# Feed-forward input slabs multiplied unsplit in fp32, in column tiles of TensorE

## The chip, the cores and the metric

The kernel runs on the 8 cores of one Trainium2 chip. Every core works on its own 64 of the 512 prompt tokens and on one of the 8 decode samples, and no core waits for another. The time is device microseconds of the slowest core; lower is better. Each core has TensorE (PE in the rows; PEld is its weight load), VectorE (DVE), ScalarE (ACT), GpSimd (POOL) and SyncE (SP), which here only issues DMAs. TensorE runs at 2.4 GHz or, where the granted clock of a row is 0.50, at 1.2 GHz.

## The reference, cut to what matters

One decoder layer: a projection, dilated-window attention beside RWKV-7 time mixing, an output projection, a LayerNorm, a gated feed-forward with a causal convolution over three tokens, and a second LayerNorm.

```python
h, ... = token_mixer(...)                      # attention heads beside RWKV heads, then @ w_out
x1 = layer_norm(ALPHA * x + h, ln1_g, ln1_b)
hu = x1 @ w_ffn_in                             # (tokens, 1024) @ (1024, 2 * 2816)
gate_pre, up = hu[..., :D_FF], hu[..., D_FF:]
ext = concatenate([conv_prev, gate_pre])       # two earlier rows of the gate
c = conv(ext, conv_w) + conv_b                 # depthwise, three taps
f = (silu(c) * up) @ w_ffn_out                 # (tokens, 2816) @ (2816, 1024)
y = layer_norm(ALPHA * x1 + f, ln2_g, ln2_b)
```

All inputs and results are fp32.

## The kernel before

`layer` writes one program per engine by hand, in program order; semaphores are the only order between engines. Each core handles 67 token columns in the late part: 2 halo tokens of its left neighbour (for the convolution), 64 of its own (`OWN`) and the decode sample (`NC` = 67, `HALO` = 2, `OT` = 66).

The weights of the late part come as 19 slabs of 128 x 4096 fp32 (2 MB; the last is half): slabs 0 and 1 are w_out, 2 to 12 (`L_FF` on, `N_FF` = 11) w_ffn_in, each with 256 gate and 256 up columns for all 8 contraction tiles, and 13 to 18 (`L_DOWN` on, `N_DOWN` = 6) w_ffn_out. Slabs 1 to 18 use a ring of five places (`raw` three, `raw_late`, `raw_last`); SyncE issues slab l once TensorE has used slab l - 5 (`slab_used`).

A product of precision fp32 is made of three fast products. ScalarE writes the rounded high half of a slab (`slab_high`, into a ring of three, `s_hi`), VectorE the remainder over the raw slab (`slab_low`, names `slab_lows`, `late_low`, `last_low`), and TensorE multiplies high by high, high by low and low by high (`half_product`), 512 columns at a time.

The feed-forward runs over i = 0 to 10. TensorE does `ff_product(i)` (24 matmuls into bank i % 2) and then `ff_turn(i - 1)`, the transposes that bring channels onto partitions. ScalarE copies the product (`ff_copy`), does `ff_silu` and the high half of h (`ff_high`). VectorE does `ff_conv(i - 1)`, one `slab_low`, `ff_low(i - 2)` and `ff_gate(i - 1)`. Then TensorE multiplies h with the six slabs of w_ffn_out; the last transposes, `ff_turn(10)`, stand between the first and the second of these slabs. `norm(1)` and the store of y follow.

Ahead of that lies the end of the RWKV chain. `wave_end(1)` makes the last wave's terms (`nu_later`, `xf`), `chain_u(3)` (`s`, `wt`) the last block's, then y is summed in four banks, from the state (`rfm`, `s`), the values (`kr`, `vtok`) and the corrections (`br`, `nu`); group norm (`yy`, `jtmp`), w_out (slab 0 with the attention half, `mix_hi` and `first_high`), then slab 1, and `norm(0)` give x1. `keep_clock` issues matmuls whose result nobody reads; four of 128 x 512 stand ahead of the transposes of x1 (`WARM_LN`). Line 1665 is the helper that issues every matmul, line 1118 the one for VectorE's two-input operations, so rows are told apart by their names.

Of the kernel before, what the change touches and what calls it, by code (L numbers as in the profile page):

```python
# [15 lines left out]
P = 128  # L16
# [77 lines left out]
WARM_START, WARM_LN = 5, 4  # L94
# [45 lines left out]
def layer(nc, a):  # L140
# [139 lines left out]
    x1_hi = sb(r2c, "x1_hi", [P, KT, NC], F32R)  # L280
    x1_lo = sb(r2c, "x1_lo", [P, KT, NC], F32R)
    cstate = sb(r2c, "cstate", [P, FT, 2])
    lst = sb(r2c, "lst", [NC, 8])
    hu = sb(r2c, "hu", [NC, 2, AW])
# [33 lines left out]
    with ExitStack() as before:  # L318
        jshift = sb(before, "jshift", [P, CC, NJ - 1])
    kr = sb(perm, "kr", [P, 2, 4 * OT])  # L320
    with ExitStack() as before:
        kown = sb(before, "kown", [P, CC, NC])
# [6 lines left out]
    zq = hu[:, :, :].rearrange("p a f -> p (a f)")  # L329
# [16 lines left out]
    def wait_landed(engine, l):  # L346
        k = (l - 1) % RING if l else RING
        engine.wait_ge(slab_landed[k], 16 * ((l - 1) // RING + 1) if l else 16)

# [24 lines left out]
    def pair_banks(k, p=slice(0, P)):  # L374

        return banks[p, 2 * k:2 * k + 2, 0:4 * HD]

# [334 lines left out]
    def _(ac):  # L712
# [315 lines left out]
        def slab_high(l):  # L1028
            n = slab_size(l)
            wait_landed(ac, l)  # L1030
            if l > HIGH:
# [24 lines left out]

        ac.wait_ge(nu_ready, NB)
        slab_high(2)

        ac.wait_ge(state_ready, NB)  # L1060
        slab_high(3)
        norm(0)
        for k in range(2):
            ac.wait_ge(x1t_ps, k + 1)
            ac.activation(x1_hi[:, 4 * k:4 * k + 4, :], banks[:, 4 + k, 0:4 * NC].rearrange("p (c t) -> p c t", c=4),
                          ACT.Copy).then_inc(x1_split, 1)
            own(x1_split)
        slab_high(4)

        def ff_copy(i):  # L1070
# [4 lines left out]
            ac.activation(hu[:, i % 2, :], banks[0:NC, i % 2, :], ACT.Copy, scale=par[0:NC, COL["halo"]:COL["halo"] + 1])\  # L1075
# [13 lines left out]
        for i in range(N_FF):  # L1089
            ff_copy(i)  # L1090
            slab_high(L_FF + HIGH + i)
# [4 lines left out]
        slab_high(L_DOWN + HIGH)  # L1096
        ff_high(N_FF - 2)
        ff_silu(N_FF - 1)
        slab_high(L_DOWN + HIGH + 1)
        ff_high(N_FF - 1)  # L1100
        for l in range(L_DOWN + HIGH + 2, N_LATE):
# [5 lines left out]
    def _(ve):  # L1107
# [438 lines left out]
        def slab_low(l):  # L1546
            n = slab_size(l)
            ve.wait_ge(slab_hi, l + 2)
# [40 lines left out]
        slab_low(2)  # L1589
        ve.wait_ge(xo_landed, 32)  # L1590
        norm(0, xo)
        for k in range(2):
            ve.wait_ge(x1_split, k + 1)
            tt(x1_lo[:, 4 * k:4 * k + 4, :], banks[:, 4 + k, 0:4 * NC].rearrange("p (c t) -> p c t", c=4),
               x1_hi[:, 4 * k:4 * k + 4, :].bitcast(F32), ALU.subtract).then_inc(x1_low, 1)
        slab_low(3)
        slab_low(4)

        def ff_conv(i):

            ve.wait_ge(hut_ps, i + 1)
            g = banks[:, 4 + i % 2, 0:2 * NC].rearrange("p (f t) -> p f t", f=2)
            f = slice(2 * i, 2 * i + 2)

            ve.tensor_copy(gbuf[:, f, 0:OT], g[:, :, 0:OT])  # L1605
# [779 lines left out]
```

## Time and profile before

| | |
|---|---|
| time, median of 3 runs | 421.46 us (420.42 to 422.05) |
| time of the profiled execution | 419.71 us |
| its span, slowest core (core 0) | 417.9 us |
| spans of the 8 cores | 411.3 to 417.9 us |
| busy: PE, DVE, ACT | 387.1, 304.2, 213.0 us |
| HBM read | 60.46 MB |

The rows come from core 0 of this one execution unless they say core 5. The span begins with the first and ends with the last instruction of a core. A matmul's row gives its start and an end that is modelled: in a series the distance of the starts counts, and some 0.17 to 0.2 us at the end of the series are its way through the array. An fp32 matmul appears as two matmul records, one in the fast format (the halves) as one. Of the form 128\*64 in such a row, the first number is the rows and the second the columns of the array that the matmul uses.

### The profile page before, as it was taken

The numbers are of one execution on the slowest core, as the hardware profiler recorded it, in microseconds if no ns is written. First come the engines' busy times: TensorE is split into PE (matmuls) and PEld (weight loads), VectorE is DVE, ScalarE is ACT, GpSimd is POOL, SyncE is SP. The second block draws the span as 40 slices with busy tenths as digits, with TensorE's granted clock in tenths as the row PEclk, the third lists the DMA queues.
The fourth block names the chain that finished last, engine by engine and source line by source line (L and its number), as shares of the span: only waits on it lengthen the run. The fifth ranks groups of instructions, "written<-read, shape, count | busy, mean of one in ns | idle before, by whom it ended". The sixth has DMA issues, their size and how long they took to land. (4 is left out here: it accounts for less than half of the span.)

```text
span 417.9 us, 9127 instructions; the slowest of 8 cores (411.3 to 417.9 us)
## 1 busy us (share of the span) xinstructions
PE 387.1 (93%) x3916; PEld 310.3 (74%) x3916; DVE 304.2 (73%) x482; ACT 213.0 (51%) x262; POOL 14.9 (4%) x13
## 2 busy tenths in 40 slices
PE   7899999999999998999999999899989999898893
PEld 3799999999999886776888788886446655454451
DVE  2668963899762544896555867836997999999974
ACT  4487445463353445244243324464358868686731
POOL 0000000000000230000000000000100000000400
PEclk9999999999999999999999999658989999999998
DMA  7882144432110510010000039963938999999000
GB/s 215 291 249 102 53 158 157 148 122 84 52 52 3 166 30 16 15 29 16 13 3 2 16 129 350 331 202 83 293 136 267 360 339 332 342 351 349 37 6 25
DMA packets 11141, 61.90 MB, mean 148 GB/s; under 512 B 2774, under 2 KB 3186, under 8 KB 8156
## 3 DMA queue, kind: packets, MB, share of 16 engines
q1 hardware_dynamic: 11100, 61.31, 44.5%
q8 instruction: 31, 0.51, 0.5%
q14 instruction: 10, 0.08, 0.1%
HBM read 60.46 MB, written 0.85 MB: 147 GB/s over the span
## 5 line engine op out<-in xcount | busy, mean ns | idle before, releaser
L1665 PE MATMUL banks<-x_lo,w_hi 128*128 128x258 f32 x272 | 76.7, 284 | 1.4 <-DVE x_lo L1118 1.4
L1665 PE MATMUL banks<-x_hi,w_hi 128*128 128x258 f32 x272 | 76.6, 289 | 1.1 <-ACT x_hi L810 1.1
L1665 PE MATMUL banks<-x_hi,w_lo 128*128 128x258 f32 x272 | 76.6, 283 | 0.0
L1665 PEld LDWEIGHTS banks<-x_hi,w_hi 128*128 128x128 f32 x272 | 50.6, 189 | 4.0 <-issue 2.3
L1665 PEld LDWEIGHTS banks<-x_lo,w_hi 128*128 128x128 f32 x272 | 51.4, 189 | 2.1 <-DVE x_lo L1118 1.2
L1665 PEld LDWEIGHTS banks<-x_hi,w_lo 128*128 128x128 f32 x272 | 51.3, 189 | 0.0
L1118 DVE TENSOR_TENSOR slab_lows<-raw,s_hi 128x4096 fp32r<-128x4096 f32 (+1 forms) x12 | 50.8, 4243 | 0.0
L1033 ACT ACTIVATE s_hi<-raw 128x4096 fp32r<-128x4096 f32 (+1 forms) x12 | 41.7, 3486 | 0.4
L1665 PE MATMUL banks<-s_hi,x_hi 128*67 128x512 f32 x88 | 35.6, 405 | 0.0
L1665 PE MATMUL banks<-s_hi,x_lo 128*67 128x512 f32 x88 | 34.0, 397 | 0.0
L719 ACT ACTIVATE w_hi<-w_raw 128x1024 fp32r<-128x1024 f32 x17 | 18.0, 1061 | 28.3 <-DMA w_raw<-in_w 28.2
L1118 DVE TENSOR_TENSOR pp<-banks,cst 128x512 f32<-128x512 f32 x28 | 17.8, 685 | 16.8 <-PE banks L1665 16.6
L1665 PEld LDWEIGHTS banks<-xt,pp 64*64 64x64 f32 x704 | 23.3, 135 | 7.1 <-DVE pp L1118 5.2
L1118 DVE TENSOR_TENSOR w_lo<-w_raw,w_hi 128x1024 fp32r<-128x1024 f32 x17 | 20.7, 1225 | 9.1 <-ACT w_hi L719 8.6
L1665 PE MATMUL banks<-xt,pp 64*64 64x64 f32 x704 | 25.0, 220 | 0.2 <-DVE pp L1118 0.2
L953 ACT ACTIVATE xx<-banks 128x512 f32<-128x512 f32 x24 | 14.3, 597 | 18.6 <-PE banks L1917 18.1
L1665 PE MATMUL banks<-slab_lows,x_hi 128*67 128x512 f32 x56 | 22.8, 408 | 0.0
L1665 PE MATMUL banks<-xx,at 64*64 64x64 f32 x640 | 16.1, 224 | 4.7 <-ACT xx L953 4.7
L1665 PEld LDWEIGHTS banks<-xx,at 64*64 64x64 f32 x640 | 14.7, 134 | 7.1 <-ACT xx L953 7.1
L1665 PE MATMUL banks<-s_hi,h_hi 128*67 128x512 f32 x44 | 17.4, 396 | 1.2 <-ACT s_hi L1033 1.2
L1665 PEld LDWEIGHTS banks<-s_hi,x_lo 128*67 128x67 f32 x88 | 12.4, 141 | 7.7 <-issue 0.6
L1665 PEld LDWEIGHTS banks<-s_hi,x_hi 128*67 128x67 f32 x88 | 12.3, 140 | 7.6 <-issue 0.4
(339 smaller groups left out, 767.1 us busy)
## 6 DMA issues: line engine op xcount, KB each, us to landing
raw<-in_late SPq DMA_DIRECT2D x11, 2048.0 KB, 13.6
w_raw<-in_w SPq DMA_DIRECT2D x17, 512.0 KB, 3.4
raw_late<-in_late SPq DMA_DIRECT2D x3, 2048.0 KB, 13.0
raw_last<-in_late SPq DMA_DIRECT2D x3, 2048.0 KB, 12.5
own_raw<-in_w_qr SPq DMA_DIRECT2D x3, 1024.0 KB, 5.6
x_raw<-in_x SPq DMA_DIRECT2D x4, 516.0 KB, 8.8
first_float<-in_late SPq DMA_DIRECT2D x1, 2048.0 KB, 8.7
abias<-in_abias SPq DMA_DIRECT2D x8, 132.0 KB
```

Source lines behind the costliest of these rows:

```text
L719: ac.activation(w_hi[:, s % W_RING, :], w_raw[:, s % W_RING, :], ACT.Copy).then_inc(w_hi_ready, 1)
L953: ac.activation(xx[:, k, :].rearrange("p (b t) -> p b t", b=2), pair_banks(k), ACT.Copy).then_inc(x_ready, 1)
L1033: ac.activation(slab_high_half(l)[:, 0:n], slab_raw(l)[:, 0:n], ACT.Copy).then_inc(slab_hi, 1)
L1118: return ve.tensor_tensor(out, a0, a1, op)
L1665: return pe.matmul(out, l, r, start=start, stop=stop)
```

## The change

The w_ffn_in slabs (2 to 12) are no longer split into halves. x1, transposed, stays fp32 (`x1t`) and is multiplied with the raw slab. For each of 8 contraction tiles the 64 own tokens are the stationary side of two matmuls over 256 columns, gate columns into partitions 0 to 63 of the bank and up columns into 64 to 127. The three other tokens (2 halo, 1 sample) lie in `extra`, padded with zeros to 32 columns, and are the stationary side of four matmuls over 128 columns, each with a quarter of the bank's partitions. The transposes are three of 128 x 128 in place of four of 67 tokens; the halo's factor is applied in `extra`; `ff_conv` has two more small copies (`parts`, `ext`).

`split_count` counts the splits that remain, of slabs 0, 1 and 13 to 17. On ScalarE `slab_high(13)` and `slab_high(14)` stand in rounds 9 and 10 of the loop and the others behind it. On VectorE `slab_low(13)` stands in round 10 behind `ff_gate(9)`, the others behind `ff_gate(10)`. The last slab, 18, is multiplied unsplit in fp32 with `hh`. `slab_low(2)` ahead of `norm(0)` gives way to a memset of `extra`.

Around y: three `keep_clock` matmuls of 256 columns ahead of `wave_end(1)`; the eight (`kr`, `vtok`) matmuls ahead of `chain_u(3)`, the four (`rfm`, `s`) in a row behind it; four matmuls of slab 0 between the two of the group norm; six instead of four `keep_clock` matmuls ahead of x1's transposes.

```diff
-WARM_START, WARM_LN = 5, 4
+WARM_START, WARM_LN, WARM_CHAIN = 5, 6, 3
+GATE = 2 * P
+EXTRA = 32
+AT_EXTRA = 2 * P
+LAST = N_LATE - 1
...
+    def split_count(l):
+        return l + 2 if l < L_FF else l - N_FF + 2
...
         for i in range(N_FF):
             ff_copy(i)
-            slab_high(L_FF + HIGH + i)
             if i:
                 ff_silu(i - 1)
             if i >= 2:
                 ff_high(i - 2)
-        slab_high(L_DOWN + HIGH)
+            if i >= N_FF - 2:
+                slab_high(L_DOWN + i - (N_FF - 2))
         ff_high(N_FF - 2)
         ff_silu(N_FF - 1)
...
+        for l in range(L_DOWN + 2, LAST):
             slab_high(l)
...
-        slab_low(2)
+        link(ve.memset(extra[:, :, :], 0.0))
         ve.wait_ge(xo_landed, 32)
         norm(0, xo)
...
         def ff_product(i):
-            slab_ready(L_FF + i)
+            l = L_FF + i
+            wait_landed(pe, l)
             if i >= 2:
                 pe.wait_ge(hu_copied, i - 1)
...
+            for k in range(KT):
+                if i == 0 and k in (0, 4):
+                    pe.wait_ge(x1_split, k // 4 + 1)
+                for m in range(2):
+                    x = slice(k * AW + GATE * m, k * AW + GATE * (m + 1))
+                    mm(banks[rows(m), i % 2, 0:GATE], x1t[:, k, HALO:OT], slab_raw(l)[:, x], k == 0, k == KT - 1)
+            for k in range(KT):
+                if i == 0 and k in (0, 4):
+                    pe.wait_ge(x1_low, 2 * (k // 4) + 2)
+                for b in range(4):
+                    x = slice(k * AW + P * b, k * AW + P * (b + 1))
+                    ins = mm(banks[EXTRA * b:EXTRA * (b + 1), i % 2, quarter(2)], extra[:, k, :], slab_raw(l)[:, x], k == 0, k == KT - 1)
             ins.then_inc(slab_used, 1)
```

On TensorE at the end of the RWKV chain, before:

```order
L1665 MATMUL banks<-nu_later,xf 128x64 x8
L1665 MATMUL banks<-s,wt 128x128 [waits wt_ready,state_ready]
L1665 MATMUL banks<-s,wt 128x128 x3
L1665 MATMUL banks<-rfm,s 128x66
L1665 MATMUL banks<-kr,vtok 64x66 x2
...
L1665 MATMUL banks<-br,nu 64x66 [waits nu_ready]
```

and after:

```order
L1671 MATMUL banks<-nu_later,xf 128x64 x8
L1671 MATMUL banks<-kr,vtok 64x66 x8
L1671 MATMUL banks<-s,wt 128x128 [waits wt_ready,state_ready]
L1671 MATMUL banks<-s,wt 128x128 x3
L1671 MATMUL banks<-rfm,s 128x66 x4
L1671 MATMUL banks<-br,nu 64x66 [waits nu_ready]
```

The eight value matmuls moved ahead of the last block's product, and full-width and half-width matmuls no longer take turns.

On VectorE from the last but one block of the feed-forward loop to `norm(1)`, before (the gate products `hh` of blocks 9 and 10 are the first and the second here):

```order
L1118 TENSOR_TENSOR hh<-conv,banks 128x2x64 [waits h_lo_ready,h_hi_ready,silu_ready]
L1118 TENSOR_TENSOR hh<-conv,banks 128x2 [waits dve_chain]
L1605 COPY gbuf<-banks 128x2x66 [waits hut_ps,hh_ready]
...
L1121 SCALAR_TENSOR_TENSOR conv<-gbuf,par,conv 128x67 [waits dve_chain] x4
L1118 TENSOR_TENSOR slab_lows<-raw,s_hi 128x4096 [waits slab_hi]
L1118 TENSOR_TENSOR h_lo<-hh,h_hi 128x134 [waits h_hi_ready]
L1118 TENSOR_TENSOR hh<-conv,banks 128x2x64 [waits h_lo_ready,h_hi_ready,silu_ready]
L1118 TENSOR_TENSOR hh<-conv,banks 128x2 [waits dve_chain]
L1118 TENSOR_TENSOR slab_lows<-raw,s_hi 128x4096 [waits slab_hi,hh_ready]
L1118 TENSOR_TENSOR h_lo<-hh,h_hi 128x134 [waits h_hi_ready]
L1118 TENSOR_TENSOR slab_lows<-raw,s_hi 128x2048 [waits slab_hi]
```

and after:

```order
L1124 TENSOR_TENSOR hh<-conv,ext 128x2 [waits dve_chain]
L1124 TENSOR_TENSOR slab_lows<-raw,s_hi 128x4096 [waits slab_hi,hh_ready]
L1611 COPY gbuf<-banks 128x2x64 [waits hut_ps]
...
L1127 SCALAR_TENSOR_TENSOR conv<-gbuf,par,conv 128x67 [waits dve_chain] x4
L1124 TENSOR_TENSOR h_lo<-hh,h_hi 128x134 [waits h_hi_ready]
L1124 TENSOR_TENSOR hh<-conv,banks 128x2x64 [waits h_lo_ready,h_hi_ready,silu_ready]
L1124 TENSOR_TENSOR hh<-conv,ext 128x2 [waits dve_chain]
L1124 TENSOR_TENSOR late_low<-raw_late,s_hi 128x4096 [waits slab_hi,hh_ready]
L1124 TENSOR_TENSOR last_low<-raw_last,s_hi 128x4096 [waits slab_hi]
L1124 TENSOR_TENSOR slab_lows<-raw,s_hi 128x4096 [waits slab_hi] x2
```

Before, the remainders made here were those of slabs 16, 17 and 18; those of 13, 14 and 15 stood in earlier rounds of the loop. After, they are those of slabs 13, 14, 15, 16 and 17.

On TensorE at the same place, after (the rounds of the loop, slab 13, the last transposes, slab 14; in the rows left out, slab 13's other matmuls):

```order
L1671 MATMUL banks<-raw,x1t 64x256 [waits hu_copied,slab_landed1]
L1671 MATMUL banks<-raw,x1t 64x256 x15
L1671 MATMUL banks<-raw,extra 32x128 x32
L2264 MATMUL banks<-cst,hu 128x128 [waits hh_ready,hu_copied]
L2264 MATMUL banks<-cst,hu 128x128 x2
L1671 MATMUL banks<-s_hi,h_hi 67x512 [waits h_lo_ready,slab_lo,slab_hi]
...
L2264 MATMUL banks<-cst,hu 128x128 [waits hh_ready,hu_copied]
L2264 MATMUL banks<-cst,hu 128x128 x2
L1671 MATMUL banks<-s_hi,h_hi 67x512 [waits h_lo_ready,slab_lo,slab_hi]
```

The order of these blocks is that of before; what the waits on `slab_lo` stand for in VectorE's order is what moved.

## Rows read from the trace of the kernel before

**Rows 1.** Spans and mean granted clock of the cores.
```profile
core 0: 417.9 us, clock 0.968
core 5: 411.3 us, clock 0.988
```

**Rows 2.** Chain of waits: start us, us, what.
```profile
291.89 5.87 DVE slab_lows L1118 x2
...
396.96 14.03 PE banks L1665 x60
```

**Rows 3.** Windows: us, busy of PE, PEld, DVE, ACT, POOL (instructions), clock, DMA share, GB/s.
```profile
265.20:285.70 20.50, 19.08 (x112) 17.66 (x113) 9.24 (x15) 7.30 (x7) 0.00 (x0) 0.50 0.62 209
306.00:309.60 3.60, 3.60 (x10) 1.95 (x10) 3.47 (x3) 3.57 (x2) 0.00 (x0) 0.53 0.08 32
322.00:391.00 69.00, 62.71 (x296) 36.75 (x295) 66.75 (x121) 51.07 (x41) 0.00 (x0) 1.00 0.95 326
```

**Rows 4.** VectorE's groups, 322 to 391 us: count | busy us, mean ns | idle.
```profile
L1118 DVE TENSOR_TENSOR slab_lows<-raw,s_hi 128x4096 fp32r<-128x4096 f32 x6 | 26.5, 4419 | 0.0
L1121 DVE SCALAR_TENSOR_TENSOR conv<-gbuf,par,conv 128x67 f32<-128x67 f32 x40 | 8.8, 281 | 0.0
L1616 DVE TENSOR_SCALAR conv<-gbuf,par 128x67 f32<-128x67 f32 x20 | 5.4, 312 | 0.4
L1118 DVE TENSOR_TENSOR hh<-conv,banks 128x128 f32<-128x128 f32 (+1 forms) x20 | 4.5, 223 | 1.5
L1605 DVE COPY gbuf<-banks 128x132 f32<-128x132 f32 x11 | 3.2, 295 | 0.3
L1118 DVE TENSOR_TENSOR h_lo<-hh,h_hi 128x134 fp32r<-128x134 f32 x9 | 2.6, 291 | 0.0
```

**Rows 5.** ScalarE's groups in the same stretch.
```profile
L1033 ACT ACTIVATE s_hi<-raw 128x4096 fp32r<-128x4096 f32 x7 | 25.4, 3632 | 0.3
L1086 ACT ACTIVATE h_hi<-hh 128x134 fp32r<-128x134 f32 x10 | 3.2, 317 | 1.1 <-DVE hh L1118 0.8
L1081 ACT ACTIVATE conv<-conv 128x134 f32<-128x134 f32 x10 | 3.2, 317 | 16.2 <-DVE conv L1121 16.2
```

**Rows 6.** Timeline of TensorE, core 0: start us, us, operation [idle before].
```profile
54.14 1.07 PE L1665 MATMUL banks<-ksq,cst 128*32 128x258 f32 x8
...
186.92 1.61 PE L1665 MATMUL banks<-xx,at 64*64 64x64 f32 x64 [0.31 <-ACT xx L953]
...
256.10 2.08 PE L1665 MATMUL banks<-xt,pp 64*64 64x64 f32 x64
...
259.11 1.04 PE L1917 MATMUL banks<-cst,xt 128*128 128x128 f32 x8
```

**Rows 7.** Timeline of TensorE, core 0, from 266.6 us, at the half clock.
```profile
266.62 3.68 PE L1665 MATMUL banks<-nu_later,xf 128*128 128x64 f32 x16 [1.51 <-DVE xf L1424]
270.23 1.98 PE L1665 MATMUL banks<-xf,kktok 128*64 128x128 f32 x16
...
284.00 1.96 PE L1665 MATMUL banks<-nu,btok_later 128*128 128x128 f32 x8
285.80 0.62 PE L1665 MATMUL banks<-yy,cst 128*128 128x268 f32 x2
```

**Rows 8.** The same place on core 5, at the full clock.
```profile
267.02 2.32 PE L1665 MATMUL banks<-nu_later,xf 128*128 128x64 f32 x16 [1.57 <-DVE xf L1424]
...
275.74 0.44 PE L1665 MATMUL banks<-rfm,s 128*128 128x66 f32 x2
...
276.37 0.44 PE L1665 MATMUL banks<-rfm,s 128*128 128x66 f32 x2
...
277.54 0.64 PE L1665 MATMUL banks<-br,nu 128*64 128x66 f32 x16
278.11 1.16 PE L1665 MATMUL banks<-nu,btok_later 128*128 128x128 f32 x8
279.11 0.62 PE L1665 MATMUL banks<-yy,cst 128*128 128x268 f32 x2
```

**Rows 9.** Timeline of core 0 around the first LayerNorm, TensorE and VectorE.
```profile
296.62 2.01 PE L1665 MATMUL banks<-slab_lows,mix_hi 128*67 128x512 f32 x8
298.47 3.60 PE L1665 MATMUL banks<-cst 128*128 128x512 f32 x8
301.11 0.68 DVE L1572 SCALAR_TENSOR_TENSOR z<-xo,banks 67x512 f32<-67x512 f32 x1
304.75 0.46 PE L2230 MATMUL banks<-cst,x 67*128 67x67 f32 x4 [2.68 <-DVE x L1121]
305.84 0.42 PE L1665 MATMUL banks<-s_hi,x_hi 128*67 128x512 f32 x1
```

**Rows 10.** A window of core 5 in the chain; columns as in rows 3.
```profile
268.50:272.00 3.50, 3.50 (x25) 3.05 (x25) 2.52 (x2) 1.22 (x3) 0.00 (x0) 0.51 1.10 337
```

## What the change does to the time, predicted from the rows above

> **What bounds the kernel now.** The reader begins with the page's busy line (PE 387.1 of 417.9 us): TensorE is hardly idle, but that is an average. The chain of waits says what ends last where: from 291.89 us on it runs mostly over VectorE's remainder passes, and only its end is one series of 60 matmuls on TensorE [rows 2]. VectorE's groups from 322 to 391 us, ten rounds of the feed-forward, bear that out: 66.75 of 69.0 us busy [rows 3], so 6.9 us a round. Of a round, 4.4 us are one remainder pass, 0.88 and 0.54 the convolution, 0.45 the gate, 0.3 the copy, 0.26 the low half of h [rows 4]. TensorE is busy for 62.71 us of the same stretch and has slack. The DMA moves 326 GB/s there, one 2.1 MB slab in 6.4 us; its share of 0.95 is also near its end.
>
> The clock comes next. Core 0 multiplies at 1.2 GHz for 20.5 us from 265.2 us on [rows 3], in the RWKV chain's end. From the first `nu_later` matmul to `yy` it takes 19.2 us (266.62 to 285.80) [rows 7], core 5 12.1 us (267.02 to 279.11) [rows 8], and their spans differ by about as much, 6.6 us [rows 1]. The time is that of the slowest core, so this stretch counts in full.
>
> Last the first LayerNorm: the product ends at about 298.5, but VectorE begins its second half at 301.11 us, behind a remainder pass; x1's transposes start at 304.75, the feed-forward at 305.84 [rows 9]. From there to TensorE's last matmul (396.96 + 14.03 = 410.99 [rows 2]) are 105.15 us, and 6.9 us follow that the change leaves alone. The report adds 1.8 us to the span (419.71), and the median of the runs lies 1.75 us above that execution.
>
> **A round of the feed-forward.** It loses 24 fast matmuls of 0.23 us (60 take 14.03 less 0.17 [rows 2]), 5.5 us, one ScalarE pass of 3.63 and one VectorE pass of 4.42 us [rows 4, 5]. Its new matmuls are fp32 in two pieces each. An fp32 piece of 512 columns is 0.43 us apart from the next: 8 pieces in 3.60 [rows 9]; so 256 columns are 0.215 and 128 columns 0.108. Do the column tiles run side by side? At the half clock, pieces of 128 columns take (1.96 - 0.2) / 8 = 0.22 us at full width and (1.98 - 0.25) / 16 = 0.108 us in the 64-column form [rows 7]: two at a time, at no loss. Two 32-column groups do too: 8 pieces of 258 columns in 1.07 us, where one after another they need 8 x 0.215 = 1.72 [rows 6]. Four groups over all rows are in no row. The nearest: 64 pieces on two tiles of 64 x 64 take 2.08 us, and 64 on four such tiles, two of them at a time in its order, 1.61 [rows 6]; this is only possible if more than two run at once where the groups change. So four at once is what I take, with two at once as the other end.
>
> Own tokens: 8 tiles x 2 pieces x 0.217 = 3.5 us. Others: 8 x 2 x 0.11 = 1.75 us, or 3.5 if only two run. Transposes: 3 x (1.04 - 0.17) / 8 = 0.33 us [rows 6]. Changing between full and half width costs too: on core 5 one turn of (`rfm`, `s`) and (`kr`, `vtok`) takes 276.37 - 275.74 = 0.63 us, of which two full pieces are 0.24 (8 take 0.95) and two pairs 0.14 (8 pairs take 0.57) [rows 8]; 0.25 is left for two changes. A round has three, 0.4 us. Sum: 6.0 us on TensorE (5.8 to 7.8).
>
> The Trainium skill (TensorE: Matmul & The Clock Gate, "Measured speedup vs the span model") gives three column tiles a speedup of 2.38 and four row tiles 3.07, so not the full count. As an estimate from that page the other tokens' part would be 4 / 3.1 times 1.75 = 2.25 us and the round 6.5 us. The pairs above lose nothing in a series, so I keep 6.0 us; the other is a rival below.
>
> VectorE then needs 0.55 us for four copies (0.3 for the large, three small ones), 1.4, 0.45 and 0.26, with the silu between some 3.4 us; ScalarE less. A slab is issued four rounds, 24 us, ahead of its use; at 6.4 us a slab the DMA falls back by 0.4 us a round, 4 us in all: it stays hidden. TensorE sets the pace, and 11 rounds take 65.6 us (the first has no transposes). At 6.9 us they took ten more before, but in them VectorE also made the remainders of slabs 13 to 15.
>
> **The seam to w_ffn_out.** This is the term that decides. TensorE ends the transposes `ff_turn(9)` at 65.6 us after the start of the feed-forward and then wants slab 13 in halves. VectorE's order has `slab_low(13)` in round 10 behind `ff_conv(9)`, which needs those transposes: 0.2 to the start, convolution 1.9, silu 0.32, high half of h 0.32 [rows 5], low half 0.26, gate 0.5, remainder 4.34: 7.9 us, in which TensorE has nothing. VectorE's idle 2.6 us of each earlier round hold no remainder pass. Then slab 13: 24 x 0.23 = 5.5 us, and `ff_turn(10)`, 0.33, stands behind it. `slab_low(14)` is queued behind `ff_conv(10)`, `ff_low(9)` and `ff_gate(10)`, and these need `ff_turn(10)`: 0.2 + 1.9 + 0.3 + 0.5 + 4.34 and hand-overs = 7.4 us, TensorE idle again. From there VectorE makes slabs 15, 16 and 17 faster (4.4 us) than TensorE uses them (5.5 us). So: 65.6 + 7.9 + 5.5 + 0.3 + 7.4 + 4 x 5.5 + 3.4 (slab 18, unsplit: 8 fp32 pieces of 0.43) = 112.1 us against 105.15, +7.0.
>
> What the two idle stretches do to the clock: before, TensorE was idle for 2.68 us ahead of 304.75 [rows 9], and the stretch from 306.0 us ran at 1.2 GHz: 10 matmuls in 3.6 us instead of 15.7 [rows 3], 1.3 to 1.6 us lost. Two stretches of nearly 8 us each should bring it to 1.2 GHz twice. At 1.6 to 3.2 us a time I take 2.4, +4.8 us in all, with 0 and 6.4 as ends. The skill's rule on the same page ("HAM oscillation — how this bites in real kernels") is that each wait for data that lets the array fall idle makes the next burst start at the half clock; by it the sum is 116.9 us, without it 112.1.
>
> **The way to x1.** Without `slab_low(2)` VectorE starts the second half of z when the product is there, 2.5 us earlier. But the six `keep_clock` matmuls take 6 x 0.86 = 5.1 us from 298.5, to 303.6, and the transposes stand behind them: -1.2 us (ends: -2.5 and 0). The matmuls between those of the group norm fill a gap of about 0.5 us that is then bounded by `slab_low(1)`. Around y, seven changes of width become three (0.125 us each), and (`rfm`, `s`) runs while VectorE makes `nu`; but eight matmuls now stand in front of `chain_u(3)`: -0.4 us (ends -1.1 and +0.7).
>
> **The clock in the chain.** Three fp32 matmuls of 256 columns, 6 x 0.215 = 1.3 us, stand where TensorE waits 1.51 us [rows 7], so they are free at 2.4 GHz and cost 1.1 us at 1.2 GHz. They are the densest work there. If they shorten core 0's half-clock stretch to that of core 5, its 7.1 us go; since the clock had fallen at 265.2, before they start, not all of it will. I take 5 less 1 = -4 us (ends -8.8, if the 3.4 us at 1.2 GHz that core 5 had [rows 10] go as well, and +1).
>
> **Sum.** -1.2 - 0.4 - 4 + 7.0 + 4.8 = +6.2 us on the profiled 419.7: 425.9, and 427.7 as a median of runs.
>
> **Rivals.**
> - TensorE stays at 2.4 GHz throughout, in the chain and over the two waits. For it: core 5 was at the half clock for only 3.5 us of the chain [rows 10]. Against it: waits of 7.9 and 7.4 us are longer than any of before. It takes away 4.8 more in the chain and 4.8 behind the waits: 418.1 us, faster than before. It decides once the clock gives back over 8.4 us of the sum.
> - Four column groups run at 3.1 / 4 of the full count: 11 x 0.5 us more, 433 us. For it the page above; against it the pairs.
> - Only two groups run at once: 11 x 1.75 = 19.3 us more, 447 us. For it: no row shows four groups in a series; against it the 1.61 us of 64 pieces.
> - VectorE keeps its 6.9 us a round: 11 x 0.9 = 10 us more, 437.6 us; no remainder pass is left in its first ten rounds.
>
> **How the numbers follow.** My forecast 0.70 (its own range 422 to 431.5), the full clock 0.10, the page's rate 0.11, two groups 0.07, others 0.02. Predicted 427.5 us. The range, 419.5 to 434.5, leaves out the two groups and half of the full clock. This kernel's runs tell a change of 0.5% (2.1 us) from none: under 419.35 faster, over 423.6 slower. Faster 0.09 (most of the full clock), same 0.13 (its rest and the low end of mine), slower 0.78.
>
> **What would show it.** Right: rounds of 6.0 us with VectorE idle for about 2.6 us in each; PE waiting twice for a VectorE pass over a slab, 7.9 us ahead of slab 13 and 7.4 us ahead of slab 14, and a granted clock of 0.5 behind each; transposes of x1 starting straight behind `keep_clock`; 32 `extra` matmuls (64 pieces) in 1.9 us; cores closer together than 6.6 us. Wrong: `extra` at 3.5 us, a round over 6.5 us, a DMA landing ending TensorE's waits, or w_ffn_out starting without a wait.

## The result and the profile after

The changed kernel takes 434.26 us, median of 4 runs (425.18 to 469.21), against 421.24 us for the kernel before; the ratio is 1.0131 (95% interval 1.0073 to 1.0189). In three of these four runs some cores had a lower clock and stand apart, so the median is high, and this ratio and those below leave such runs out; here it is made of three runs of 425 to 428 us, one of the four and two more. On another chip, beside the experiments below, the kernel took 427.85 us, ratio 1.0169 (1.0131 to 1.0208). So the change costs 5.5 to 7 us.

Two cores of the profiled execution, 0 and 6, are as short as any; rows of after come from core 0. Spans and mean clock (answering to [rows 1]):

```profile
core 0: 421.4 us, clock 0.977
core 1: 430.7 us, clock 0.945
core 6: 420.3 us, clock 0.975
```

The page's line of busy time, us and share of the span, for its slowest core:

```profile
PE 394.8 (92%) x4703; PEld 324.2 (75%) x4703; DVE 257.0 (60%) x494; ACT 168.4 (39%) x249; POOL 10.3 (2%) x13
```

VectorE went from 304.2 to 257.0 busy us and ScalarE from 213.0 to 168.4, as the removed passes should do. TensorE's rise from 387.1 to 394.8 is mostly that of this one core, which had 23.9 us at 1.2 GHz in the chain; in the run beside the experiments it is 388.2. The last round of the feed-forward, the timeline of TensorE (start, us, operation):

```profile
356.31 3.67 PE L1671 MATMUL banks<-raw,x1t 128*64 128x256 f32 x32
359.91 1.95 PE L1671 MATMUL banks<-raw,extra 128*32 128x128 f32 x64
361.80 0.55 PE L2264 MATMUL banks<-cst,hu 128*128 128x128 f32 x3
```

The slabs start 5.97 us apart: 3.60 for the own tokens, 1.89 for the others, 0.48 for the transposes, each with its change of width. Windows of the feed-forward and of the seam, the place where w_ffn_in ends and w_ffn_out begins (columns as in rows 3):

```profile
297.10:362.50 65.40, 65.22 (x1086) 46.37 (x1086) 23.54 (x121) 15.22 (x30) 0.00 (x0) 1.00 0.90 307
362.50:371.00 8.50, 0.05 (x1) 0.08 (x2) 7.00 (x14) 5.08 (x6) 0.00 (x0) 0.79 1.01 342
371.00:378.00 7.00, 7.00 (x24) 4.03 (x25) 0.00 (x0) 0.00 (x0) 0.00 (x0) 0.76 0.55 190
386.00:391.00 5.00, 5.00 (x12) 2.72 (x13) 5.00 (x2) 2.00 (x1) 0.00 (x0) 0.50 0.00 0
```

In [rows 3] VectorE was busy for 66.75 of 69.0 us; here it is for 23.54 of 65.40, and TensorE has no gap in eleven rounds. Then come the two waits. What TensorE waited for from 297 to 415 us (us in total, times, longest), and VectorE's timeline over them:

```profile
PE banks L1671 <- issue: 16.0, 2, 8.6
```

```profile
362.82 0.29 DVE L1611 COPY gbuf<-banks 128x128 f32<-128x128 f32 x1 [2.76 <-PE banks L2264]
...
365.47 0.30 DVE L1124 TENSOR_TENSOR h_lo<-hh,h_hi 128x134 fp32r<-128x134 f32 x1 [0.79 <-ACT h_hi L1094]
365.90 0.29 DVE L1124 TENSOR_TENSOR hh<-conv,banks 128x128 f32<-128x128 f32 x1
366.23 0.16 DVE L1124 TENSOR_TENSOR hh<-conv,ext 128x2 f32<-128x2 f32 x1
366.43 4.42 DVE L1124 TENSOR_TENSOR slab_lows<-raw,s_hi 128x4096 fp32r<-128x4096 f32 x1
378.56 0.29 DVE L1611 COPY gbuf<-banks 128x128 f32<-128x128 f32 x1 [7.71 <-PE banks L2264]
...
381.39 4.43 DVE L1124 TENSOR_TENSOR late_low<-raw_late,s_hi 128x4096 fp32r<-128x4096 f32 x1
```

And the chain of waits at the first of them (start us, us, what):

```profile
365.47 3.63 ACT s_hi L1047
369.10 1.85 issue
370.95 7.25 PE banks L1671 x24
```

This is a place where the chain misleads. It names a ScalarE pass and then 1.85 us of "issue". That pass makes the high half of slab 14, not 13, and had long ended. VectorE's rows tell more: `slab_low(13)` runs from 366.43 to 370.85, and TensorE starts at 370.95. Between the two waits VectorE is idle for 7.71 us, for `ff_turn(10)`, while TensorE multiplies slab 13 at a granted clock that averages 0.76; 24 matmuls take 7.25 us where 5.5 would do. The clock is 0.79 already in the window of the wait itself, so the half clock begins inside the wait, and only part of a stretch falls on work. Behind the second wait the clock is 0.50 again.

The end of the chain and the way to x1, the same core, which had the full clock there (answering to [rows 7] and [rows 9]):

```profile
266.64 1.56 PE L1671 MATMUL banks<-cst 128*128 128x256 f32 x6
268.31 2.00 PE L1671 MATMUL banks<-nu_later,xf 128*128 128x64 f32 x16
...
278.35 0.62 PE L1671 MATMUL banks<-yy,cst 128*128 128x268 f32 x2
...
290.93 5.31 PE L1671 MATMUL banks<-cst 128*128 128x512 f32 x12
296.08 0.66 PE L2235 MATMUL banks<-cst,x 67*128 67x67 f32 x8
297.12 3.24 PE L1671 MATMUL banks<-raw,x1t 128*64 128x256 f32 x28 [0.39 <-ACT x1t L1074]
```

From `xf` to `yy` it is 10.0 us, from `yy` to the feed-forward 18.8.

In four stages, for the slowest core of the profiled execution of each kernel (both core 0; for after the run beside the experiments). "xf" is the start of the first `nu_later` matmul, "yy" of the first `yy` one, T0 of the feed-forward's first, "end" the end of TensorE's last:

| us | before | after | difference |
|---|---|---|---|
| start to xf | 266.6 | 271.5 | +4.9 |
| xf to yy | 19.2 | 10.8 | -8.4 |
| yy to T0 | 20.0 | 18.8 | -1.2 |
| T0 to end | 105.1 | 117.7 | +12.6 |
| end to the span's end | 7.0 | 7.2 | +0.2 |
| span | 417.9 | 425.9 | +8.0 |

The slowest core before is the one with the longest half-clock stretch in the chain; after, one whose xf came late, with a stretch of 6.8 us that began ahead of it. Over all eight cores the means are: xf at 267.7 before and 268.9 after, xf to yy 14.6 and 10.1, T0 to end 105.0 and 117.2.

### The profile page after: what moved, and what is told of

It is laid out like the page before. It is cut to its first block, busy times and chain, and to the rows that moved or that the text cites. A ratio compares the mean times of both kernels' runs of the same rounds, so it can differ in the third digit from the quotient of the medians.

```text
span 430.7 us, 10700 instructions; the slowest of 8 cores (420.3 to 430.7 us)
## 1 busy us (share of the span) xinstructions
PE 394.8 (92%) x4703; PEld 324.2 (75%) x4703; DVE 257.0 (60%) x494; ACT 168.4 (39%) x249; POOL 10.3 (2%) x13
## 4 chain that ended last, share of the span: by engine, by line
PE 85%; ACT 6%; DVE 4%; issue 2%; DMA 2%; SPq 0%; ACTq 0%; DVEq 0%
PE banks L1671 80%; ACT xx L967 2%; ACT s_hi L1047 2%; DMA x_raw<-in_x 2%; PE banks L2264 1%; PE banks L1920 1%; PE banks L1881 1%; DVE slab_lows L1124 1%; PE banks L1975 1%; DVE jtmp L1561 0%; PE banks L1787 0%; DVE off L1408 0%; DVE conv L1127 0%; DVE z L1127 0%; ACT L915 0%
## 5 line engine op out<-in xcount | busy, mean ns | idle before, releaser
L1671 PE MATMUL banks<-x_hi,w_lo 128*128 128x258 f32 x272 | 77.5, 286 | 0.0
L1671 PE MATMUL banks<-s_hi,h_hi 128*67 128x512 f32 x40 | 17.6, 440 | 16.0 <-issue 16.0
L1671 PEld LDWEIGHTS banks<-xt,pp 64*64 64x64 f32 x704 | 24.2, 137 | 7.1 <-DVE pp L1124 5.2
L1611 DVE COPY gbuf<-banks 128x128 f32<-128x128 f32 x11 | 3.2, 292 | 40.1 <-PE banks L2264 40.1
L1671 PE MATMUL banks<-xt,pp 64*64 64x64 f32 x704 | 25.9, 222 | 0.2 <-DVE pp L1124 0.2
L1671 PE MATMUL banks<-raw,x1t 128*64 128x256 f32 x224 | 25.7, 382 | 0.4 <-ACT x1t L1074 0.4
L1671 PEld LDWEIGHTS banks<-raw,x1t 128*64 128x64 f32 x224 | 15.9, 137 | 8.2 <-issue 1.5
L1671 PEld LDWEIGHTS banks<-s_hi,h_hi 128*67 128x67 f32 x40 | 6.1, 154 | 20.7 <-issue 17.8
L1124 DVE TENSOR_TENSOR slab_lows<-raw,s_hi 128x4096 fp32r<-128x4096 f32 x4 | 17.7, 4422 | 3.4 <-ACT s_hi L1047 3.4
L1083 ACT ACTIVATE hu<-banks 128x384 f32<-128x384 f32 x11 | 5.4, 489 | 32.5 <-PE banks L1671 30.5
L1671 PE MATMUL banks<-s_hi,h_lo 128*67 128x512 f32 x40 | 17.3, 433 | 0.0
```

Source lines behind the costliest of these rows:

```text
L1083: ac.activation(hu[:, i % 2, 0:AT_EXTRA + P], banks[:, i % 2, 0:AT_EXTRA + P], ACT.Copy)\
L1124: return ve.tensor_tensor(out, a0, a1, op)
L1611: ve.tensor_copy(gbuf[:, f, HALO:OT], g[:, :, 0:OWN])
L1671: return pe.matmul(out, l, r, start=start, stop=stop)
```

## Experiments

Theory: the rounds are 6.0 us and leave VectorE time; the loss is two waits that VectorE's order of work makes, and the half clock behind them; the gain is the keep_clock matmuls in the chain. Rivals: the DMA stands behind the waits, the half clock costs nothing, the gain in the chain comes from the order around y.

### The changed kernel again

No edit; the measure for the others.

> The changed kernel, unchanged, as the measure for the three runs beside it on the same chip. Every theory: about 425 to 428 us where the run is undisturbed, ratio to the kernel before 1.01; TensorE idle 8.6 us ahead of slab 13 and 7.4 us ahead of slab 14, 117 us from the feed-forward's first matmul to TensorE's last.

427.85 us, ratio 1.0169 (1.0131 to 1.0208). Waits of 8.6 and 7.4 us on all eight cores; T0 to end 116.7 to 117.9 us. The spans of the cores lie 5.3 to 8.1 us apart in the five runs that the ratio is made of.

### The second wait alone

```diff
-            if j == 1:
+            if j == 0:
                 ff_turn(N_FF - 1)
```

> Only ff_turn(10) moves, from behind slab 13 to ahead of it. Theory (the second wait is VectorE's queue, convolution 10 and what follows, started only by ff_turn(10)): convolution 10 then runs beside slab 13's product, slab_low(14) ends while or shortly after TensorE is on slab 13, the wait of 7.4 us ahead of slab 14 shrinks to 1 to 2 us, its half-clock stretch goes with it, and the kernel is 6 to 8 us faster than the changed one (418 to 421 us), about equal to the kernel before. Rival (TensorE waits ahead of slab 14 for ScalarE's high half or for the slab to land, and VectorE is only the last by a little): the wait shrinks by under 2 us. Rival on the clock (the wait ahead of slab 13 alone brings on the whole price): the second half-clock stretch stays, and only 5 to 6 us are gained.

418.49 us, ratio to before 0.9921 (0.9885 to 0.9956): 10 us less than the changed kernel, more than expected. T0 to end is 106.9 us in the median of the cores, 10.2 less. TensorE's row of slab 13, VectorE's next copy, and the window from the start of slab 14 on:

```profile
371.75 0.66 PE L1671 MATMUL banks<-s_hi,h_hi 128*67 128x512 f32 x1 [7.21 <-issue]
```

```profile
371.57 0.28 DVE L1611 COPY gbuf<-banks 128x128 f32<-128x128 f32 x1
...
374.38 4.43 DVE L1124 TENSOR_TENSOR late_low<-raw_late,s_hi 128x4096 fp32r<-128x4096 f32 x1
```

```profile
378.50:405.00 26.50, 26.24 (x107) 14.21 (x105) 14.32 (x7) 8.75 (x4) 0.00 (x0) 1.00 0.12 43
```

VectorE goes from `slab_low(13)` straight into convolution 10, and `slab_low(14)` is done at 378.8; slab 14 starts at 378.91. That is the whole second wait gone with TensorE's order alone, so ScalarE's high half or a landing did not stand behind it. I had written 1 to 2 us left of the second wait: at the full clock slab 13 would have ended 1.5 us earlier and TensorE would have waited for just that. It was at the half clock there, so the slower product and the wait lie on top of each other, and by these rows the half clock behind the first wait costs nothing any more. The second half-clock stretch went with its wait. The rival of one price for the whole seam falls.

### Both waits

```diff
             ff_copy(i)
+            if i == N_FF - 2:
+                slab_high(L_DOWN + 1)
+            if i == N_FF - 1:
+                slab_high(L_DOWN + 2)
+                ff_high(N_FF - 3)
+                slab_high(L_DOWN + 3)
             if i:
                 ff_silu(i - 1)
-            if i >= 2:
+            if 2 <= i < N_FF - 1:
                 ff_high(i - 2)
-            if i >= N_FF - 2:
-                slab_high(L_DOWN + i - (N_FF - 2))
+            if i == N_FF - 3:
+                slab_high(L_DOWN)
         ff_high(N_FF - 2)
+        slab_high(L_DOWN + 4)
         ff_silu(N_FF - 1)
-        for l in range(L_DOWN + 2, LAST):
-            slab_high(l)
...
-        for i in range(N_FF):
-            if i:
-                ff_conv(i - 1)
+        for i in range(1, N_FF - 2):
+            ff_conv(i - 1)
             if i >= 2:
                 ff_low(i - 2)
-            if i:
-                ff_gate(i - 1)
-            if i == N_FF - 1:
-                slab_low(L_DOWN)
+            ff_gate(i - 1)
+        slab_low(L_DOWN)
+        ff_conv(N_FF - 3)
+        ff_low(N_FF - 4)
+        ff_gate(N_FF - 3)
+        slab_low(L_DOWN + 1)
+        slab_low(L_DOWN + 2)
+        ff_conv(N_FF - 2)
+        ff_low(N_FF - 3)
+        ff_gate(N_FF - 2)
+        slab_low(L_DOWN + 3)
+        ff_low(N_FF - 2)
+        slab_low(L_DOWN + 4)
         ff_conv(N_FF - 1)
-        ff_low(N_FF - 2)
         ff_gate(N_FF - 1)
-        for l in range(L_DOWN + 1, LAST):
-            slab_low(l)
```

The first part is ScalarE's order (`slab_high(13)` now ends round 8, `slab_high(17)` stands behind `ff_high(9)`), the second VectorE's.

> TensorE's order is unchanged. ScalarE and VectorE make the halves of slabs 13 to 17 inside rounds 8 to 10 and ahead of convolution 10, in the idle time of each round. Theory (the order at the seam is all that is wrong; a round of 6.0 us with VectorE busy 3.4 has room for the passes): both waits fall below 2 us, no half-clock stretch behind them, 97 to 101 us from the feed-forward's first matmul to TensorE's last in place of 117, time 406 to 410 us, ratio to the kernel before 0.965 to 0.975. Rival 1 (the passes do not fit: a pass of 4.4 us in front of a convolution delays the gate products, which TensorE's later transposes need): rounds 9 and 10 grow from 6.0 to 7 to 8 us, 103 to 106 us in all, 412 to 415 us. Rival 2 (the DMA is next: TensorE reaches slab 14 some 15 us sooner than now and the slabs land too late): TensorE waits on a landing in slabs 15 to 18, 108 us or more, over 417 us.

410.77 us (407.44 to 415.69), ratio 0.973 (0.9682 to 0.9779): 17 us below the changed kernel and 10 below the one before. On core 0:

```profile
355.32 4.43 DVE L1129 TENSOR_TENSOR slab_lows<-raw,s_hi 128x4096 fp32r<-128x4096 f32 x1 [2.80 <-ACT s_hi L1047]
```

```profile
358.35 1.95 PE L1681 MATMUL banks<-raw,extra 128*32 128x128 f32 x64
360.23 0.55 PE L2274 MATMUL banks<-cst,hu 128*128 128x128 f32 x3
...
367.73 0.42 PE L1681 MATMUL banks<-s_hi,h_hi 128*67 128x512 f32 x1 [1.09 <-ACT s_hi L1047]
```

```profile
348.78 3.67 PE L1681 MATMUL banks<-raw,x1t 128*64 128x256 f32 x32
...
354.74 3.67 PE L1681 MATMUL banks<-raw,x1t 128*64 128x256 f32 x32
```

```profile
357.46 3.62 ACT L1047 ACTIVATE s_hi<-raw_late 128x4096 fp32r<-128x4096 f32 x1 [1.86 <-DMA raw_late<-in_late]
363.21 4.42 DVE L1129 TENSOR_TENSOR late_low<-raw_late,s_hi 128x4096 fp32r<-128x4096 f32 x1
```

The pass over slab 13 is done at 359.7 us, before the last transposes (those of `ff_turn(9)`), slab 13 is multiplied without a wait, and the only wait left, 1.09 us, is ahead of slab 14. The slabs of w_ffn_in still start 5.96 us apart, so the rival that the passes do not fit into the rounds falls. T0 to end is 98.3 us on four cores and at most 100.4. The row of the wait names ScalarE, but what ends it on core 0 is VectorE: its pass over slab 14 runs to 367.63 and TensorE starts at 367.73. ScalarE had waited 1.86 us for slab 14 to land; that reaches nobody here, since VectorE comes to its own pass only at 363.21, straight behind the gate products. On core 3 a landing does count:

```profile
356.03 3.62 ACT L1047 ACTIVATE s_hi<-raw 128x4096 fp32r<-128x4096 f32 x1 [1.84 <-DMA raw<-in_late]
359.75 4.43 DVE L1129 TENSOR_TENSOR slab_lows<-raw,s_hi 128x4096 fp32r<-128x4096 f32 x1 [4.61 <-ACT s_hi L1047]
364.28 0.41 PE L1681 MATMUL banks<-s_hi,h_hi 128*67 128x512 f32 x1 [0.88 <-issue]
372.17 0.41 PE L1681 MATMUL banks<-s_hi,h_hi 128*67 128x512 f32 x1 [1.85 <-ACT s_hi L1047]
```

Slab 13 lands 1.84 us late for ScalarE, so its remainder ends at 364.18, after the transposes, and TensorE waits 0.88 us ahead of slab 13 and 1.85 ahead of slab 14; T0 to end is 100.4. That is the DMA rival at a small part of its price. The median stands a little over the expected 406 to 410: core 7 of the profiled run had 13.7 us at 1.2 GHz in the chain, and was 6 us behind the next.

### TensorE kept busy through the waits

```diff
+            if j < 2:
+                keep_clock(9 - j, cst[:, 0:512])
             if l < LAST:
                 slab_ready(l)
```

> Nine matmuls of 128 x 512 in fp32 whose result nobody reads stand ahead of slab 13's wait, eight ahead of slab 14's (7.8 and 6.9 us at the full clock), so TensorE works where it idled and nothing else moves. Theory (the half clock behind each wait costs 4.5 to 5 us in all): granted clock 1.0 through the seam, 112.5 us in place of 117, 4 to 5 us faster than the changed kernel. Rival (the half clock there costs nothing, since VectorE's passes over slabs 15 to 17 set the pace behind the waits): the clock is 1.0 and the time changes by under 1 us. Rival (the clock falls for another cause, such as the VectorE and ScalarE passes beside it): the half clock stays, and the filling costs 0 to 1 us.

422.75 us, ratio 1.0041 (1.001 to 1.0072), 5 us less than the changed kernel. T0 to end is 113.1 us on seven of the cores and 113.5 on the eighth (117.1 in the median without the filling): 4.0 us. Windows of core 1, over the first wait and from there to the end:

```profile
363.00:371.50 8.50, 7.63 (x19) 3.16 (x18) 7.00 (x14) 5.06 (x6) 0.00 (x0) 1.00 1.00 336
371.50:411.00 39.50, 38.66 (x147) 20.61 (x147) 20.99 (x20) 12.57 (x6) 0.41 (x2) 1.00 0.19 64
```

Work that nobody needs, put where TensorE idled, makes the kernel faster. The clock is 1.00 beside the same VectorE and ScalarE passes, so they are not what lowered it. Both rivals fall. The waits themselves stay, and with them 8 of the 12 us.

### The four column groups

```diff
-                    ins = mm(banks[EXTRA * b:EXTRA * (b + 1), i % 2, quarter(2)], extra[:, k, :], slab_raw(l)[:, x], k == 0, k == KT - 1)
+                    ins = mm(banks[0:EXTRA, i % 2, quarter(2)], extra[:, k, :], slab_raw(l)[:, x], k == 0 and b == 0, k == KT - 1 and b == 3)
```

All four quarters are summed in one place, so the values of the halo and sample tokens are left out.

> In every round the 32 matmuls of the three other tokens all go into partitions 0 to 31, so they use one group of 32 columns of the array; this leaves out the placing of the four quarters, and the values of the halo and sample tokens are not computed. Theory (four groups run at once, and each group alone takes 0.107 us for 128 columns): 64 pieces take about 64 x 0.108 = 6.9 us in place of 1.95, a round 11 us, the kernel some 52 us slower, minus what the seam's first wait then hides. Rival (the pieces are held by their issue and by the loading of weights, not by the columns, so groups do not matter): they stay at about 2 us. Rival (groups overlap only through the array's length): 2.5 to 4 us.

```profile
300.04 7.17 PE L1671 MATMUL banks<-raw,extra 128*32 128x128 f32 x64
```

7.17 us in place of 1.95; less the 0.17 us at the end of a series, 7.00 against 1.78, a factor of 3.9. The kernel took 503 us; its slowest cores are 4 and 5, whose granted clock was 0.81 for 134 us. Cores 0 to 3, with a mean clock of 0.97 to 0.98, span 476.5 to 480.4 us, about 57 more than in the changed kernel. The issue of a piece is not what holds them, and groups do not merely overlap in part: four run at once, at nearly the full rate.

### The keep_clock matmuls in the chain, taken away

```diff
-            if w:
-                pe.wait_ge(amix_lo, 1)
-                keep_clock(WARM_CHAIN, cst[:, 0:256])
```

> The changed kernel without the three keep_clock matmuls ahead of wave_end(1). Theory (they shorten the half-clock stretch in the chain, but come after it has begun): cores again have stretches of 3.4 to 20 us at 1.2 GHz from about 266 us, as all eight cores of the kernel before had, where seven of eight cores of the changed kernel, in the run beside the others, had 3.4 us or none; from nu_later's first matmul to yy 12 to 15 us in the mean of the cores in place of 10.4, and the kernel is 2 to 4 us slower than the changed one (430 to 432 us). Rival 1 (the clock there recovered because of the new order around y, which comes later, or by itself): the stretches are as short as with them, the first nu_later matmul starts 0 to 1.3 us earlier, the time is the same or up to 1.3 us less. Rival 2 (the wait for the low half of the attention result, which stands ahead of them, holds the chain up): 1 to 3 us faster.

433.26 us, ratio 1.0302 (1.0273 to 1.033), 5.4 us slower than the changed kernel, which was measured on another chip. xf to yy is 11.6 to 18.5 us, mean 15.5 (with them 10.1 in the run beside the experiments, 11.5 in the profile of the section before), and every core has a stretch at 1.2 GHz of 3.4 to over 20 us. Windows from 264 to 284 us, columns as in rows 3; without the three matmuls cores 0 and 3:

```profile
264.00:284.00 20.00, 18.45 (x134) 17.42 (x132) 11.88 (x16) 10.43 (x11) 0.00 (x0) 0.59 0.86 294
...
264.00:284.00 20.00, 19.46 (x142) 18.33 (x143) 11.02 (x15) 9.32 (x9) 0.00 (x0) 0.57 0.74 245
```

and with them core 4 of the changed kernel's second profile, one of its four cores without a stretch there:

```profile
264.00:284.00 20.00, 19.85 (x177) 16.14 (x175) 16.75 (x25) 9.97 (x11) 0.00 (x0) 1.00 0.94 289
```

A clock of 0.59 and 134 matmuls against 1.00 and 177 in the same 20 us.

### The same matmuls in the kernel before

```diff
+            if w:
+                pe.wait_ge(amix_lo, 1)
+                keep_clock(3, cst[:, 0:256])
             pe.wait_ge(xt_ready, 2 * (NLEV - 1) * (w + 1) - 1)
```

> The kernel before with one part of the change alone: the three keep_clock matmuls of 256 columns ahead of wave_end(1). Theory (they are worth in this kernel what they were worth in the changed one, where without them all eight cores had half-clock stretches of 3.4 to 20.5 us in the chain): the stretches shrink to 6.8 us or none on at least six cores, from nu_later's first matmul to yy 10.7 to 11.4 us in place of 12.3 to 19.4, and the time falls by 4 to 6 us, to 415 to 417 us (ratio 0.986 to 0.990). Rival (they only work together with the new order around y): stretches of 6.8 to 20 us stay on most cores and the time is the same.

416.82 us, ratio 0.9906 (0.9874 to 0.9939): -3.9 us. xf to yy 10.4 to 11.1 us on all cores in place of 12.1 to 19.2; five cores with no half-clock stretch there. They do not need the new order around y.

### The order around y as before

```diff
+        chain_u(NB - 1)
         for h in range(H):
...
-            mm(banks[p, c, 0:OT], vtok[:, 1, hs], kr[:, g, j * OT:(j + 1) * OT], True, False)
-        chain_u(NB - 1)
-        for c in range(CC):
-            mm(banks[:, c, 0:OT], s0[:, c, :], rfm[:, c, 0:OT], False, False)
+            if g == 0:
+                mm(banks[:, c, 0:OT], s0[:, c, :], rfm[:, c, 0:OT], True, False)
+            mm(banks[p, c, 0:OT], vtok[:, 1, hs], kr[:, g, j * OT:(j + 1) * OT], False, False)
```

> The changed kernel with the order around y of before: the last block's product first, then (rfm, s) and (kr, vtok) in turns. Theory (a change between full and half width costs 0.125 us, seven in place of three, and the (rfm, s) matmuls no longer run beside VectorE's nu): from nu_later's first matmul to yy 0.4 to 1.1 us longer on cores at the full clock (10.7 to 11.3 in place of 10.2 to 10.3 us), the time about 0.5 us more or not to be told apart. Rival (the eight matmuls ahead of chain_u(3) delay it by their 0.6 us, so the order of before is better): 0 to 0.7 us shorter. Rival on the clock (this order keeps the array denser and so is what holds the full clock): half-clock stretches of 6.8 us and more come back on most cores.

Ratio 1.0183 (1.0144 to 1.0222) against 1.0169: the times are not told apart. The traces are: xf to yy 10.4 to 10.5 us on five cores that had the full clock, against 9.9 to 10.0. So the order is worth 0.5 us on such cores, and the clock does not need it.

### Fewer matmuls ahead of x1, on top of both waits

```diff
-WARM_START, WARM_LN, WARM_CHAIN = 5, 6, 3
+WARM_START, WARM_LN, WARM_CHAIN = 5, 4, 3
```

> The kernel with the halves made inside rounds 8 to 10 (e_fixed), and four in place of six keep_clock matmuls ahead of x1's transposes. Theory (in e_fixed the transposes start straight behind keep_clock, 5.1 us long, and VectorE's x is ready at 294.3 us, 0.2 us before they start): only about 0.2 us can be gained, and TensorE is idle 1.5 us ahead of the transposes; if that brings a stretch of 3.4 us at 1.2 GHz at the start of the feed-forward, as the kernel before had, it costs 1.7 us: 0 to 1.5 us slower than e_fixed, 411 to 412.5 us. Rival (the transposes could start up to 1.2 us sooner and the clock holds): 0.5 to 1.2 us faster, 409.6 to 410.3 us.

Ratio 0.979 (0.9741 to 0.9838), not told apart from 0.973. The trace, core 1:

```profile
290.08 3.60 PE L1681 MATMUL banks<-cst 128*128 128x512 f32 x8
293.98 0.47 PE L2245 MATMUL banks<-cst,x 67*128 67x67 f32 x4 [0.30 <-DVE x L1132]
```

The transposes start 3.9 us after keep_clock's first in place of 5.15 (290.93 to 296.08 in the changed kernel), yy to T0 is 17.6 us in place of 18.8 on every core, and no core has a half-clock stretch at T0. I had read x's end wrongly: the rival was right on the 1.2 us, though the time does not resolve it.

### More keep_clock, in the same place or earlier

Both start from the kernel of "Both waits" (`e_fixed`), which ran once more beside them as `f_ref`. `f_chain6` is the first edit; `f_early` the second, with 5, 4, 3.

```diff
-WARM_START, WARM_LN, WARM_CHAIN = 5, 6, 3
+WARM_START, WARM_LN, WARM_CHAIN = 5, 4, 6
```

```diff
             if i in (10, 11):
+                if i == 11:
+                    pe.wait_ge(amix_lo, 1)
+                    keep_clock(2, cst[:, 0:256])
                 own_scores(i - 10)
```

> The kernel e_fixed once more, as the measure for the two runs beside it on the same chip: 408 to 411 us, ratio to the kernel before about 0.973.

409.55 us, ratio 0.9752 (0.9708 to 0.9795). Four cores have a stretch in the chain, of 3.4 or 6.8 us. Three cores also have 3.4 us at 1.2 GHz at the wait ahead of slab 14, which is 1.9 to 2.5 us on them, and T0 to end is 100.8 to 101.2 us there; so the seam is not free of the clock's price in this order either.

> e_fixed with six keep_clock matmuls of 256 columns ahead of wave_end(1) in place of three, and four in place of six ahead of x1's transposes. Theory (more of them in the same place come after the clock has fallen, at 264 to 267 us, so they shorten a stretch little, and 12 pieces of 0.107 us no longer fit in the wait): nu_later's first matmul 0.6 to 1.3 us later on every core, stretches of 3.4 to 6.8 us still on some cores, time 0 to 1 us more than e_fixed, of which 1.2 us come back ahead of the transposes. Rival (the stretches are decided by how much work stands there): none of the eight cores has a stretch in the chain, cores within 4 us of each other, 1 to 3 us faster than e_fixed.

Ratio 0.9749 (0.9693 to 0.9806), from three runs. Seven of eight cores still have 3.4 or 6.8 us at 1.2 GHz, and xf comes at 272.0 us in the mean, in place of 269.8: 2.2 us later, more than the 1.3 expected, given back only in part ahead of x1. More in this place is no help.

> e_fixed with two more keep_clock matmuls of 256 columns ahead of own_scores(1), some 3 us before the place of the three, and four in place of six ahead of x1's transposes. Theory (the clock falls at 264 to 267 us because of the loosely filled stretch before it; work put there holds it): stretches in the chain on at most one core in eight, 0.9 us of matmuls more on the path, 1.2 us back ahead of the transposes, the slowest core within 6 us of the fastest, 1 to 3 us faster than e_fixed. Rival (the fall has another cause, such as the stalls of 0.5 to 1.6 us in mid-series on some cores): stretches as often as in e_fixed, the time the same or up to 1 us more.

409.45 us (lowest 406.87), ratio 0.9706 (0.9663 to 0.9749), the lowest of all, though its interval overlaps with that of `f_ref`, and it too has two matmuls fewer ahead of x1, worth 1.2 us. Here, in the window of core 3, and from 264 us to TensorE's last matmul on every core, the clock stays at 1.00:

```profile
264.00:284.00 20.00, 19.96 (x196) 17.01 (x193) 16.43 (x22) 11.77 (x14) 0.00 (x0) 1.00 0.95 317
```

One core (4) had 3.4 us at 259.9. xf to yy is 9.9 us on all eight. So the place counts, not the amount: the falls of the other runs begin mostly at 264 to 270 us, five matmuls of which two stand ahead of that leave none in this profile, and six that stand where it begins leave seven. What the two matmuls act on is not settled. They stand right ahead of the series (`rfm`, `bx`), and with them its stall in mid-series is gone on seven of eight cores, where `f_ref` has it on all eight:

```profile
265.11 0.44 PE L1681 MATMUL banks<-rfm,bx 64*128 64x66 f32 x3 [1.05 <-issue]
```

That is core 0 of `f_ref`; on core 3 of this run the series is whole:

```profile
265.14 1.11 PE L1681 MATMUL banks<-rfm,bx 64*128 64x66 f32 x16
```

The one core that still stalls (5, 1.03 us) keeps the full clock too, so the stall alone does not bring the fall, but this run does not tell the denser stretch from the stalls that went.

## Why the prediction was right, and where it missed

It said 427.5 us, slower, because of two waits for VectorE at the seam, and both are there. That the sum came out so close is partly luck, as some of its terms missed in opposite directions. By its own steps:

- **A round of 6.0 us**: 5.97. Own 3.5 (3.60), others 1.75 (1.89), four groups at once as taken; the single-group run shows that it is the groups. The Trainium skill ("TensorE: Matmul & The Clock Gate", "Measured speedup vs the span model") gives three column tiles a speedup of 2.38 and four row tiles 3.07; here four column tiles gave 3.9 against one, so the measurement decides, and the rival of 3.1 falls.
- **The rounds hide DMA and VectorE**: right; TensorE is busy for 65.22 of 65.40 us, and VectorE idles for 2.40 us ahead of its copy in a round (2.76 in the last) where 2.6 was worked out.
- **The first wait, 7.9 us**: 8.6, missed by 0.7. VectorE starts 0.46 us after the last transpose and not 0.2, from the convolution's end to the pass (silu, both halves of h, gate) it is 1.74 us for 1.40, and the pass takes 4.42 for 4.34.
- **The second wait, 7.4 us**: 7.39. Moving the one call took it away.
- **The half clock, +4.8 us**: 4.0 by the run with the waits filled. The trace shows a stretch of 6.8 or 10.2 us at each wait on every core; it begins inside the wait, so only part of it is paid for, and the first hides its own price if the second wait is gone. The Trainium skill ("TensorE: Matmul & The Clock Gate", "HAM oscillation — how this bites in real kernels") says that a wait which lets the array idle makes the next burst start at the half clock; the trace agrees, with slab 13 at a mean clock of 0.76 and 0.50 behind the second wait.
- **Seam and rounds together**: +7.0 and +4.8 predicted, 11.8; measured +12.0 (105.1 to 117.1, median of the cores), of which 8.0 stay when the waits are filled. So the seam and rounds were 1.0 us too low and the clock 0.8 too high: the total is right by luck to 0.2 us.
- **The way to x1, -1.2**: -1.3 (20.04 to 18.77). But it could have been -2.4: with two keep_clock matmuls fewer the feed-forward started 1.2 us sooner, and no core had a half-clock stretch there.
- **The order around y, -0.4**: -0.5.
- **The clock in the chain, -4**: -3.9 alone in the kernel before, -5.4 in the changed kernel, each with an uncertainty of 1.4 to 2 us. The reason given was only half of it: the stretch does not just become shorter, on about half of the cores it does not come. The price was set too low in return: xf starts later by 4.9 us on the slowest core and 1.2 in the mean, where 1 us was allowed. Up to yy the slowest core gains 3.6 us (285.8 to 282.2), where this term and the one before it made 4.4.
- **Cores closer together than 6.6 us**: missed. The 6.6 us were of one execution; beside `e_after` the spread is 3.0 to 9.3 us over 20 runs of before, 6.6 in the mean, and 5.3 to 8.1 over five of after, 6.0 in the mean. The start of xf now differs by 4.3 us between cores (2.1 before), and in four of the profiled executions with these matmuls one or two cores of the eight still have a stretch of 10 to 24 us. Part of the first are stalls inside a series, as on core 7 of `e_fixed`:

```profile
266.40 0.44 PE L1681 MATMUL banks<-rfm,bx 64*128 64x66 f32 x3 [1.32 <-issue]
```

  The slowest core therefore gains less than the mean.

Left open: what lowers the clock on one core and not on another in the same run, and the stalls of up to 1.6 us in the middle of the `rfm` series. The two do not simply go together: core 0 of the kernel before had 20.5 us at the half clock without a stall in (`rfm`, `bx`), and core 3 of `e_after` had a stall of 0.77 us there and no stretch.

## What to carry to other kernels

When passes are taken out of a loop that another engine bounded, look at the passes that stayed and were once spread over it: here five remainders stood at the end of the loop and behind it, and 16 us of idle TensorE ate a gain of 10 us in the rounds (11 times 6.9 less 5.97). The engine that has become idle in the loop is where they belong; with them there the same change was 2.5 to 2.7% faster than before instead of 1.3 to 1.7% slower. And the first data-bound wait ahead of a long series has two prices, its length and the half clock that begins in it: the second was bought off here with matmuls that nobody reads, put into the wait.

## What the runs showed of the hardware

- Four 32-column groups take fp32 pieces of 128 columns over all 128 rows side by side: 64 pieces in 1.95 us, 7.17 in one group, a factor of 3.9.
- In idle stretches of 8.6 and 7.4 us began 6.8 or 10.2 us at 1.2 GHz on all cores; with TensorE idle for under 1 us at a time in the same place, none did.
- 1.3 us of fp32 matmuls nobody reads, ahead of `wave_end(1)`, were worth 4 to 5 us of 420; twice as many in that place were worth no more.
